# Down-projection matmuls of the first half placed between the up-projection's chunks, in every tile of a fused transformer layer on eight cores

## The chip, the cores and the metric

The kernel runs on the eight cores of one Trainium2 chip. Every core computes one of the eight batch elements, and the cores do not exchange data. The metric is the device time in microseconds of the slowest core. The engines are TensorE (PE), VectorE (DVE), ScalarE (ACT), GpSimd (POOL) and SyncE (SP). Each takes its instructions in order and waits on semaphores that the others raise.

## The reference, cut to what matters

One layer of an encoder: a token mixer (pooling and latent attention, merged by gates), then a gated ConvFFN. The sequence has 4096 tokens plus 16 meta tokens, D_MODEL is 1024, D_FF is 2816.

```python
h = layer_norm(concat(meta, x))
t = token_mixer(h, ...)             # pooling + block-causal attention, gates, w_out
h = layer_norm(ALPHA * h + t)
# conv_ffn
a = h @ w_up                        # 1024 -> 2 * 2816
c = causal depthwise conv of width 3 over the tokens of a, plus bias
gate, up = split(c)
f = (silu(gate) * up) @ w_down      # 2816 -> 1024
out = layer_norm(ALPHA * h + f)     # meta rows dropped
```

## The kernel before

A core walks over its sequence in 8 tiles of 512 tokens (i = 0 to 7). For each tile the work stands in a software pipeline, and every engine's program goes through the same order of tokens:

- front1(i+1): the first projections of the next tile. transposes(i): the normalized rows of tile i are transposed for the up-projection.
- period(i): the FFN of tile i and, inside it, the attention of tile i+1.
- merge(i+1): gates, projections and the output projection of tile i+1, and on VectorE the last normalization of tile i.

`stage_order` writes the order of period(i). The up-projection ("ups") has 22 chunks jc of 128 gate and 128 up channels. A chunk is two groups (br 0 and 1) of 8 matmuls of 512 columns into one PSUM bank each (L592). ScalarE writes the scaled centre tap with its bias (L811), VectorE adds the two other taps (L1101, L1104; the second one empties the bank), adds a halo of four columns (L1110), ScalarE applies SiLU (L817), and VectorE forms the product into the arena (L1118), which is the down-projection's operand. After chunk 1 stands front2(i+1), the queries, keys and values of the next tile. The down-projection ("downs") has two halves of 512 output columns. For every one of the 22 arena blocks kc and the four row blocks s there is one matmul (L608) into the accumulator of s, so 88 matmuls a half. VectorE adds a finished accumulator to the residual (L1136), which empties its bank.

Attention of tile j = i+1 has 8 heads, each with 5 + 4j items: one for the meta keys, 4j blocks of past keys and 4 blocks of its own tile. An item is a score matmul (L501) into bank 2 or 3, an exponential on ScalarE (L766) and a value matmul (L521) into bank 0 or 1, two items behind the score. On own blocks ScalarE also clears a part of the result (L770). After a head VectorE takes a reciprocal (L1029) and normalizes (L1032). The matmuls of attention are dealt out over the downs by a weight per down token: 1 from the fifth down on, 3 at the turn between the halves. The last eight downs stand behind all attention. At set places between stand VectorE's pool sums ("window") and the statistics, normalization and cast of the input of tile i+2 ("xstat", "xnorm", "xcast"; L876 to L915, with POOL computing the inverse deviation between, L1217 and L1220). `residual_l1`, four operations of L895, stands on VectorE behind the last product, ahead of these.

PSUM has eight banks. The ups rotate through all eight; from the first down on, banks 4 to 7 are the down accumulators, 0 and 1 the values, 2 and 3 the scores. Weights come in units of 512 KB through six slots, loaded by SP in the order in which TensorE gives slots back. The last tile has no attention beside it, and its second half runs row block by row block.

In a token `("down", half, kc, s)` TensorE waits for the product of chunk kc where half and s are 0. ScalarE needs a table load when it goes from SiLU to the exponential.

Of the kernel before, what the change touches and what calls it, by code (L numbers as in the profile page):

```python
# [18 lines left out]
NFC = 22  # L19
# [113 lines left out]
def stage_order(i, NT):  # L133


    dense = [("up", jc, br, kc) for jc in range(NFC) for br in range(2) for kc in range(8)]
    dense += [("down", 0, kc, s) for kc in range(NFC) for s in range(4)]
    if i < NT - 1:
        dense += [("down", 1, kc, s) for kc in range(NFC) for s in range(4)]
    else:  # L140
        dense += [("down", 1, kc, s) for s in range(4) for kc in range(NFC)]
    more = i + 1 < NT
    attn = list(attn_order(i + 1)) if more else []
    first, last = 356, len(dense) - 8
    weight = [(3.0 if 440 <= n < 444 else 1.0) if first <= n < last else 0.0 for n in range(len(dense))]
    total = sum(weight)
    marks = {}
    if more:
        marks[2 * 16] = [("front2",)]
        for g in range(4):  # L150
            marks[360 + 28 * g] = [("window", g)]
    if i + 2 < NT:
        for s in range(4):
            marks.setdefault(366 + 34 * s, []).append(("xstat", s))
            marks.setdefault(374 + 34 * s, []).append(("xnorm", s))
            marks.setdefault(396 + 34 * s, []).append(("xcast", s))
    out, credit, a = [], 0.0, 0
    for n, tok in enumerate(dense):
        out += marks.get(n, [])
        out.append(tok)  # L160
        credit += weight[n] * len(attn) / total
        while a < len(attn) and (credit >= a + 1 or n == last):
            out.append(attn[a])
            a += 1
    return out
# [27 lines left out]
def build_once(NT, table, strict):  # L193
# [17 lines left out]
    with st:  # L211
# [113 lines left out]
        def tensor_program(pe):  # L325
# [244 lines left out]
                        done_with((j0, "w", U_WO + 2 * half + q), ("wo", j0, 3, half))  # L570

            def period(i):
                down_bank, wd = {}, {}
                banks.start(0, 8, 2 if i == 0 and NT > 1 else 0)
                for tok in ORDER[i]:
                    if tok == ("down", 0, 0, 0):
                        banks.span(4, 8)
                    if tok[0] == "up":
                        jc, br, kc = tok[1:]
                        if br == 0 and kc == 0:  # L580
# [18 lines left out]
                    elif tok[0] == "down":  # L599
                        half, kc, s = tok[1:]  # L600
                        if kc == 0:
                            down_bank[s] = bank(("res2", i, s, half))
                        if s == 0 and kc % 4 == 0:
                            wd[kc // 4] = unit((i, "w", U_DN + 6 * half + kc // 4))
                        if s == 0 and half == 0:
                            pe.wait_ge(*S.at(("glu", i, kc)))
                        b = down_bank[s]
                        ins = pe.matmul(ps[b][:, :], lhsT=arena[:, kc * T + s * 128:kc * T + (s + 1) * 128],  # L608
                                        rhs=wd[kc // 4][:, (kc % 4) * 512:(kc % 4 + 1) * 512], start=kc == 0, stop=kc == NFC - 1)
                        if kc == NFC - 1:  # L610
                            ins.then_inc(*S.up("pe_downed", ("down", i, s, half)))
                            BK[("down", i, s, half)] = b
                        elif s == 3 and kc % 4 == 3:
                            ins.then_inc(*S.up("pe_downed", ("down4", i, kc, half)))
                            done_with((i, "w", U_DN + 6 * half + kc // 4), ("down4", i, kc, half))
                        if s == 3 and kc == NFC - 1:
                            done_with((i, "w", U_DN + 6 * half + 5), ("down", i, 3, half))
                    elif tok[0] == "front2":
                        front2(i + 1)
                    elif tok[0] == "score":  # L620
                        score(i + 1, tok[1])
                    elif tok[0] == "value":
                        value(i + 1, tok[1])
# [36 lines left out]
        def scalar_program(act):  # L660
# [159 lines left out]
            def period(i):  # L820
                for tok in ORDER[i]:
                    if tok[0] == "up" and tok[3] == 7:
                        jc, br = tok[1], tok[2]
                        convolve(i, jc, br)
                        if br == 0 and jc > 0:
                            silu(i, jc - 1)
                    elif tok == ("down", 0, 0, 3):
                        silu(i, NFC - 1)
                    elif tok[0] == "front2":
                        front2(i + 1)  # L830
                    elif tok[0] == "score":
                        exps(i + 1, tok[1])
                    elif tok[0] == "xstat":
                        if tok[1] == 0:
                            load_rope(i + 2)
# [36 lines left out]
        def vector_program(dve):  # L872
# [248 lines left out]
            def period(i):  # L1121
                for tok in ORDER[i]:
                    if tok[0] == "up" and tok[3] == 7:
                        jc, br = tok[1], tok[2]
                        convolve(i, jc, br)
                        if br == 0 and jc > 0:
                            product(i, jc - 1)
                    elif tok[0] == "down" and tok[2] == 0 and tok[3] == 3 and tok[1] == 0:
                        product(i, NFC - 1)
                        residual_l1(i)  # L1130
                        dve.wait_ge(*S.at(("nrm", "l1", i, 3)))
# [349 lines left out]
```

## Time and profile before

| | us |
|---|---|
| median of 3 runs | 2948.18 |
| lowest and highest run | 2829.94, 3008.71 |
| profiled execution | 2829.65 |
| its span, slowest of 8 cores | 2828.1 |
| its span, fastest of 8 cores | 2807.4 |
| busy: TensorE, VectorE, ScalarE, GpSimd | 2349.6, 1786.7, 1476.8, 255.2 |
| mean granted TensorE clock, as a share of 2.4 GHz | 0.922 |

A busy share is a mean over stages with different limits, so stages have to be read one by one: the ups of a tile, the gap between its last up matmul and the first exponential, and the window in which attention runs beside the downs. Matmuls are pipelined: the mean of one in the profile is its latency, and the distance between starts is what it costs.

### The profile page before, as it was taken

The numbers are of one execution on the slowest core, as the hardware profiler recorded it, in microseconds if no ns is written. First come the engines' busy times: TensorE is split into PE (matmuls) and PEld (weight loads), VectorE is DVE, ScalarE is ACT, GpSimd is POOL, SyncE is SP. The second block draws the span as 40 slices with busy tenths as digits, with TensorE's granted clock in tenths as the row PEclk, the third lists the DMA queues.
The fourth block names the chain that finished last, engine by engine and source line by source line (L and its number), as shares of the span: only waits on it lengthen the run. The fifth ranks groups of instructions, "written<-read, shape, count | busy, mean of one in ns | idle before, by whom it ended". The sixth has DMA issues, their size and how long they took to land.

```text
span 2828.1 us, 42097 instructions; the slowest of 8 cores (2807.4 to 2828.1 us)
## 1 busy us (share of the span) xinstructions
PE 2349.6 (83%) x11008; PEld 993.5 (35%) x11008; DVE 1786.7 (63%) x2499; ACT 1476.8 (52%) x2914; POOL 255.2 (9%) x506
## 2 busy tenths in 40 slices
PE   0442389999989998999899998998989989799796
PEld 0210144434433443344333442334423344233342
DVE  2542257876886787577865686456854478422786
ACT  0241126543665366725585357844578545787151
POOL 1110102211000100010000000010000010000100
PEclk9855699999989998999899998999989999899998
DMA  9999744445534553554355553654534445232542
GB/s 151 160 129 156 121 153 149 129 147 196 173 116 134 201 167 100 170 187 152 104 151 154 171 168 95 154 176 129 174 94 134 147 164 170 77 98 84 179 147 85
DMA packets 127151, 406.04 MB, mean 144 GB/s; under 512 B 15456, under 2 KB 22880, under 8 KB 126064
## 3 DMA queue, kind: packets, MB, share of 16 engines
q1 hardware_dynamic: 100448, 291.55, 34.4%
q0 software_dynamic: 22848, 104.25, 16.8%
q10 hardware_dynamic: 3632, 7.56, 1.1%
q8 instruction: 105, 1.72, 0.3%
q14 instruction: 118, 0.97, 0.1%
HBM read 386.95 MB, written 75.76 MB: 164 GB/s over the span
## 4 chain that ended last, share of the span: by engine, by line
PE 49%; DVE 21%; issue 12%; ACT 7%; DMA 5%; another core or an unknown queue 4%; POOL 1%; DVEq 1%; ACTq 0%; POOLq 0%; SPq 0%
PE ps L351 18%; PE ps L501 8%; PE ps L608 8%; DVE sb_cc L1101 8%; PE ps L521 7%; DVE sb_cc L1104 5%; ACT sb_pt L766 5%; PE ps L565 4%; PE ps L592 3%; DVE sb_rec L1029 2%; DMA sb_wslot<-wtb 2%; DMA sb_consts<-consts 2%; PE ps L363 1%; DVE sb_cn L945 1%
## 5 line engine op out<-in xcount | busy, mean ns | idle before, releaser
L766 ACT ACTIVATE sb_pt<-ps 128x512 bf16<-128x512 f32 (+3 forms) x1216 | 677.1, 562 | 129.3 <-PE ps L501 82.7
L592 PE MATMUL ps<-sb_hTh,sb_wslot 128*128 128x512 bf16 x2816 | 615.1, 379 | 1.6 <-DVE sb_hTh L1093 1.2
L608 PE MATMUL ps<-sb_wslot,sb_arena 128*128 128x512 bf16 x1408 | 504.9, 391 | 36.9 <-DVE sb_cc L1104 32.0
L1029 DVE RECIPROCAL sb_rec<-ps 64x512 f32<-64x512 f32 x64 | 215.0, 3359 | 388.1 <-PE ps L521 387.1
L351 PE MATMUL ps<-sb_hTx,sb_wslot 128*128 128x512 bf16 (+1 forms) x1664 | 409.9, 397 | 23.6 <-ACT sb_hTx L676 20.2
L592 PEld LDWEIGHTS ps<-sb_hTh,sb_wslot 128*128 128x128 bf16 x2816 | 273.9, 98 | 334.0 <-issue 11.7
L501 PE MATMUL ps<-sb_qa,sb_kslot 96*128 96x512 bf16 x896 | 350.7, 392 | 37.6 <-ACT sb_pt L766 23.9
L521 PE MATMUL ps<-sb_pt,sb_kslot 128*128 128x512 bf16 x896 | 345.9, 386 | 0.0
L811 ACT ACTIVATE sb_cc<-ps,sb_consts 128x512 f32<-128x512 f32 x352 | 272.4, 774 | 137.6 <-DVE sb_arena L1118 100.2
L1104 DVE SCALAR_TENSOR_TENSOR sb_cc<-ps,sb_consts,sb_cc 128x510 f32<-128x510 f32 x352 | 263.3, 748 | 38.0 <-DVE sb_cc L1101 1.8
L1101 DVE SCALAR_TENSOR_TENSOR sb_cc<-ps,sb_consts,sb_cc 128x511 f32<-128x511 f32 x352 | 262.7, 746 | 31.7 <-ACT sb_cc L811 31.3
L351 PEld LDWEIGHTS ps<-sb_hTx,sb_wslot 128*128 128x128 bf16 (+1 forms) x1664 | 164.7, 101 | 234.2 <-issue 65.4
L788 ACT ACTIVATE sb_cc<-ps,sb_consts 128x512 f32<-128x512 f32 x128 | 88.0, 688 | 253.2 <-PE ps L351 238.5
L817 ACT ACTIVATE sb_cc<-sb_cc 128x512 f32<-128x512 f32 x176 | 110.9, 630 | 183.2 <-DVE sb_cc L1110 183.1
L608 PEld LDWEIGHTS ps<-sb_wslot,sb_arena 128*128 128x128 bf16 x1408 | 138.0, 99 | 156.9 <-issue 75.0
L501 PEld LDWEIGHTS ps<-sb_qa,sb_kslot 96*128 96x128 bf16 x896 | 87.4, 98 | 270.0 <-issue 251.5
L1217 POOL TENSOR_SCALAR sb_stat<-sb_stat 128x1 f32<-128x1 f32 (+1 forms) x98 | 52.4, 535 | 1205.4 <-DVE sb_stat L879 1203.6
L1043 DVE SCALAR_TENSOR_TENSOR sb_cc<-sb_cc,ps 128x512 f32<-128x512 f32 x128 | 84.7, 683 | 82.7 <-PE ps L351 80.0
L1118 DVE TENSOR_TENSOR sb_arena<-sb_cc 128x512 bf16<-128x512 f32 x176 | 120.0, 682 | 11.6 <-ACT sb_cc L817 11.6
L521 PEld LDWEIGHTS ps<-sb_pt,sb_kslot 128*128 128x128 bf16 x896 | 88.3, 99 | 78.6 <-issue 10.8
L565 PE MATMUL ps<-sb_wslot,sb_arena 128*128 128x512 bf16 x512 | 113.1, 379 | 1.6 <-DVE sb_arena L1050 1.6
L895 DVE SCALAR_TENSOR_TENSOR sb_htm<-sb_htm,sb_stat,sb_lnbc 128x1024 f32<-128x1024 f32 x68 | 85.3, 1281 | 21.3 <-POOL sb_stat L1220 17.1
(154 smaller groups left out, 2259.1 us busy)
## 6 DMA issues: line engine op xcount, KB each, us to landing
sb_wslot<-wtb SPq DMA_DIRECT2D x432, 512.0 KB, 4.0
wtb<-wts POOLq DMA_DIRECT2D x54, 512.0 KB, 50.6
sb_kslot<-kvv SPq DMA_DIRECT2D x96, 256.0 KB, 4.6
sb_kslot<-kvk SPq DMA_DIRECT2D x96, 192.0 KB, 3.8
out<-sb_htm POOLq DMA_DIRECT2D x32, 512.0 KB, 6.0
res<-sb_xr POOLq DMA_DIRECT2D x28, 512.0 KB, 4.8
sb_htm<-res POOLq DMA_DIRECT2D x28, 512.0 KB, 7.4
sb_xr<-x POOLq DMA_DIRECT2D x26, 512.0 KB, 7.0
```

The source lines that it names most:

```text
L351: ins = pe.matmul(ps[b][0:lhsT(i).shape[1], 0:Tt], lhsT=lhsT(i), rhs=rhs(i), start=i == 0, stop=i == n - 1)
L501: pe.matmul(ps[b][0:M, n0:Tt], lhsT=K, rhs=qa[0:96, h * T + n0:h * T + Tt], start=True, stop=True).then_inc(*S.up("pe_scored", ("s", j, k)))
L521: pe.matmul(ps[o][:, n0:Tt], lhsT=V, rhs=pt[k % NP][0:M, n0:Tt], start=first, stop=last).then_inc(*S.up("pe_valued", ("pv", j, k)))
L565: ins = pe.matmul(ps[b][0:R, :], lhsT=mg, rhs=wo[kc // 4][:, (kc % 4) * 512:(kc % 4 + 1) * 512], start=kc == 0, stop=kc == 7)
L592: ins = pe.matmul(ps[b][:, :], lhsT=wu[:, kc * 256 + br * 128:kc * 256 + (br + 1) * 128], rhs=hTh[:, kc * T:(kc + 1) * T], start=kc == 0, ...
L608: ins = pe.matmul(ps[b][:, :], lhsT=arena[:, kc * T + s * 128:kc * T + (s + 1) * 128], rhs=wd[kc // 4][:, (kc % 4) * 512:(kc % 4 + 1) * 51 ...
L766: act.activation(out=p[0:M, n0:Tt], in_=ps[2 + k % 2][0:M, n0:Tt], func=AF.Exp, scale=ATTN_SCALE).then_inc(*S.up("act_exped", sig))
L811: act.activation(out=c[:, 0:T], in_=p[:, :], func=AF.Identity, bias=cst(C_CB + ch), scale=cst(C_CW + 88 + ch)).then_inc(*S.up("act_conv", ...
L1029: dve.reciprocal(out=rec[0:64, 0:Tt], in_=o[64:128, 0:Tt]).then_inc(*S.up("dve_attn", ("rec", j, h)))
L1101: dve.scalar_tensor_tensor(out=c[:, 1:T], in0=p[:, 0:T - 1], scalar=cst(C_CW + 44 + ch), in1=c[:, 1:T], op0=ALU.mult, op1=ALU.add).then_in ...
L1104: dve.scalar_tensor_tensor(out=c[:, 2:T], in0=p[:, 0:T - 2], scalar=cst(C_CW + ch), in1=c[:, 2:T], op0=ALU.mult, op1=ALU.add).then_inc(*S. ...
L1118: dve.tensor_tensor(out=arena[:, jc * T:(jc + 1) * T], in0=cv[d][:, 0:T], in1=cv[4 + d][:, 0:T], op=ALU.mult).then_inc(*S.up("dve_glu", (" ...
```

## The change

In `stage_order`, after each of the chunks 4 to 21 of the ups, four downs of half 0 are put: block kc = jc - 4, all four row blocks. That is 18 blocks, 72 matmuls. The 16 downs that are left of half 0 stand behind the ups, and then half 1 as before. `spot` is the number of tokens up to the last up chunk with its downs (424), `turn` that of the start of half 1 (440). Attention begins four tokens behind `spot` and is dealt out over 92 downs where it was 164, with the same weight of 3 at the turn. The marks of the pool sums and of the input normalization are moved with it and stand closer. Every tile has this order, the last one too.

The banks change with it: the ups rotate through banks 0 to 3 from the first down on (chunk 5), and the down of row block s takes bank 4 + s. A new token `("last",)`, two behind `spot`, is where ScalarE does the SiLU and VectorE the product of the last chunk and `residual_l1`; before, that was at the fourth down.

```diff
 def stage_order(i, NT):
-    dense = [("up", jc, br, kc) for jc in range(NFC) for br in range(2) for kc in range(8)]
-    dense += [("down", 0, kc, s) for kc in range(NFC) for s in range(4)]
+    head = {jc: 1 for jc in range(4, NFC)}
+    dense, k = [], 0
+    for jc in range(NFC):
+        dense += [("up", jc, br, kc) for br in range(2) for kc in range(8)]
+        n = head.get(jc, 0)
+        dense += [("down", 0, kc, s) for kc in range(k, k + n) for s in range(4)]
+        k += n
+    spot = len(dense)
+    dense += [("down", 0, kc, s) for kc in range(k, NFC) for s in range(4)]
+    turn = len(dense)
...
-    first, last = 356, len(dense) - 8
-    weight = [(3.0 if 440 <= n < 444 else 1.0) if first <= n < last else 0.0 for n in range(len(dense))]
+    first, last = spot + 4, len(dense) - 8
+    weight = [(3.0 if turn <= n < turn + 4 else 1.0) if first <= n < last else 0.0 for n in range(len(dense))]
...
-            marks[360 + 28 * g] = [("window", g)]
+            marks[spot + 4 + 20 * g] = [("window", g)]
...
-            marks.setdefault(366 + 34 * s, []).append(("xstat", s))
-            marks.setdefault(374 + 34 * s, []).append(("xnorm", s))
-            marks.setdefault(396 + 34 * s, []).append(("xcast", s))
+            marks.setdefault(spot + 6 + 22 * s, []).append(("xstat", s))
+            marks.setdefault(spot + 12 + 22 * s, []).append(("xnorm", s))
+            marks.setdefault(spot + 22 + 22 * s, []).append(("xcast", s))
+    marks.setdefault(spot + 2, []).insert(0, ("last",))
...
                     if tok == ("down", 0, 0, 0):
-                        banks.span(4, 8)
+                        banks.span(0, 4)
...
                         if kc == 0:
-                            down_bank[s] = bank(("res2", i, s, half))
+                            for key in banks.swap(4 + s, ("res2", i, s, half)):
+                                pe.wait_ge(*S.at(key))
...
-                        b = down_bank[s]
+                        b = 4 + s
...
-                    elif tok == ("down", 0, 0, 3):
+                    elif tok == ("last",):
                         silu(i, NFC - 1)
...
-                    elif tok[0] == "down" and tok[2] == 0 and tok[3] == 3 and tok[1] == 0:
+                    elif tok[0] == "last":
                         product(i, NFC - 1)
                         residual_l1(i)
```

## Rows read from the trace of the kernel before

**Rows 1.** The page's head.

```profile
span 2828.1 us, 42097 instructions; the slowest of 8 cores (2807.4 to 2828.1 us)
```

**Rows 2.** Costliest groups: busy, mean ns of one, idle before and its releaser.

```profile
L766 ACT ACTIVATE sb_pt<-ps 128x512 bf16<-128x512 f32 (+3 forms) x1216 | 677.1, 562 | 129.3 <-PE ps L501 82.7
L592 PE MATMUL ps<-sb_hTh,sb_wslot 128*128 128x512 bf16 x2816 | 615.1, 379 | 1.6 <-DVE sb_hTh L1093 1.2
```

**Rows 3.** Stages of tiles 0, 1, 2, 6, 7: busy time and count by engine.

```profile
core 7: us, PE busy (x) PEld busy (x) DVE busy (x) ACT busy (x) POOL busy (x), PEclk, DMA share, GB/s
...
527.10:535.50 8.40, 3.44 (x11) 0.72 (x8) 6.92 (x12) 4.07 (x7) 2.40 (x8) 0.74 0.12 33
535.50:612.00 76.50, 71.13 (x312) 29.34 (x312) 66.65 (x66) 46.13 (x106) 9.47 (x15) 0.92 0.54 162
...
986.40:1078.00 91.60, 87.21 (x394) 38.38 (x392) 77.85 (x127) 56.42 (x120) 1.80 (x2) 0.98 0.48 158
1078.00:1094.00 16.00, 3.98 (x9) 0.70 (x7) 13.76 (x24) 8.44 (x16) 1.36 (x4) 0.59 0.05 17
1094.00:1201.00 107.00, 101.50 (x442) 39.70 (x442) 67.06 (x66) 83.90 (x171) 9.45 (x15) 0.97 0.52 149
...
2421.80:2604.00 182.20, 173.26 (x698) 62.48 (x699) 46.73 (x41) 157.68 (x297) 0.00 (x0) 0.97 0.36 94
...
2763.10:2810.00 46.90, 41.25 (x176) 17.68 (x176) 32.09 (x47) 6.86 (x10) 2.21 (x5) 0.93 0.24 79
```

**Rows 4.** VectorE by line in 1030 to 1070 us, tile 2's ups.

```profile
L1104 DVE SCALAR_TENSOR_TENSOR sb_cc<-ps,sb_consts,sb_cc 128x510 f32<-128x510 f32 x20 | 15.0, 748 | 2.4 <-DVE sb_cc L1101 0.5
...
L1118 DVE TENSOR_TENSOR sb_arena<-sb_cc 128x512 bf16<-128x512 f32 x10 | 6.8, 681 | 0.0
```

**Rows 5.** Timeline, tile 6's window: start, length, three scores, one down matmul.

```profile
2522.47 0.38 PE L501 MATMUL ps<-sb_qa,sb_kslot 96*128 96x512 bf16 x1
...
2523.09 0.38 PE L501 MATMUL ps<-sb_qa,sb_kslot 96*128 96x512 bf16 x1
...
2523.52 0.38 PE L608 MATMUL ps<-sb_wslot,sb_arena 128*128 128x512 bf16 x1
2523.74 0.38 PE L501 MATMUL ps<-sb_qa,sb_kslot 96*128 96x512 bf16 x1
```

**Rows 6.** Timeline of PE, tile 2's window: two scores, two downs between.

```profile
1126.09 0.38 PE L501 MATMUL ps<-sb_qa,sb_kslot 96*128 96x512 bf16 x1
...
1126.95 0.38 PE L501 MATMUL ps<-sb_qa,sb_kslot 96*128 96x512 bf16 x1
```

**Rows 7.** Timeline, the last tile's first up groups and the first bank emptied.

```profile
2685.91 6.42 PE L592 MATMUL ps<-sb_hTh,sb_wslot 128*128 128x512 bf16 x29 [1.16 <-DVE sb_hTh L1093]
...
2689.74 0.75 DVE L1104 SCALAR_TENSOR_TENSOR sb_cc<-ps,sb_consts,sb_cc 128x510 f32<-128x510 f32 x1
```

**Rows 8.** Timeline of all engines, end of tile 2's gap.

```profile
1090.90 0.75 DVE L1104 SCALAR_TENSOR_TENSOR sb_cc<-ps,sb_consts,sb_cc 128x510 f32<-128x510 f32 x1
...
1092.72 1.28 ACT L766 ACT_TABLE_LOAD   x1
...
1094.02 1.06 ACT L766 ACTIVATE sb_pt<-ps 16x512 bf16<-16x512 f32 x2
```

**Rows 9.** Timeline of DVE, start of tile 2's window.

```profile
1093.42 4.89 DVE L895 SCALAR_TENSOR_TENSOR sb_htm<-sb_htm,sb_stat,sb_lnbc 128x1024 f32<-128x1024 f32 x4
...
1104.35 1.29 DVE L895 SCALAR_TENSOR_TENSOR sb_xr<-sb_xr,sb_stat,sb_lnbc 128x1024 f32<-128x1024 f32 x1 [0.90 <-POOL sb_stat L1220]
```

**Rows 10.** VectorE by line in 534.89 to 615.1 us, tile 0's window.

```profile
L1029 DVE RECIPROCAL sb_rec<-ps 64x512 f32<-64x512 f32 x8 | 26.9, 3359 | 4.5 <-PE ps L521 4.4
```

**Rows 11.** VectorE by line in 792 to 901 us, tile 1's window.

```profile
L1029 DVE RECIPROCAL sb_rec<-ps 64x512 f32<-64x512 f32 x8 | 26.9, 3359 | 13.2 <-PE ps L521 13.1
...
L876 DVE BATCH_NORM_STATS2 sb_stat<-sb_xr 128x6 f32<-128x512 f32 x4 | 2.8, 690 | 3.5 <-DMA sb_xr<-x 3.5
```

**Rows 12.** Stages at both ends of tile 2's window; columns as in rows 3.

```profile
1198.50:1203.60 5.10, 1.35 (x5) 0.32 (x4) 4.96 (x6) 2.17 (x4) 0.00 (x0) 1.00 0.56 204
1203.60:1207.00 3.40, 3.40 (x9) 1.20 (x8) 0.27 (x1) 0.42 (x2) 0.00 (x0) 0.51 0.00 0
...
1094.00:1101.20 7.20, 6.45 (x15) 2.02 (x16) 6.78 (x9) 3.46 (x7) 0.00 (x0) 0.50 0.00 0
```

More of the change, by code:

```diff
@@ L572, in period @@
             def period(i):
-                down_bank, wd = {}, {}
+                wd = {}
                 banks.start(0, 8, 2 if i == 0 and NT > 1 else 0)
```

## The prediction

> **What bounds the kernel now.** I read the page's head first [rows 1], then the costliest groups [rows 2], then a table of stages [rows 3], and inside the stages single lines. The cores' spans lie within 21 us, so one core stands for all. The groups show no single owner: the up-projection's matmuls (L592) hardly ever wait, and the exponentials (L766) wait for TensorE only about a tenth of a microsecond each. So what counts is who sets the pace in each stage.
>
> Three stages matter per tile, and the table has them for tile 2 (its ups, the gap, its attention window) as rows 986.4, 1078.0 and 1094.0 [rows 3].
> - Ups: 394 matmuls in 91.6 us at clock 0.98; TensorE is busy 87.2 us, the rest being the queries and keys of the next tile inside it (front2). This stage is TensorE's. VectorE runs behind: 10 chunks take it 40 us, 4.0 us each [rows 4], against 16 matmuls x 0.2165 = 3.46 us. (0.2165 us is the spacing: 40 us hold about 185 of them; the "mean" of 379 ns is pipelined latency.) Eight PSUM banks let it fall behind.
> - Gap, 16.0 us from the last up matmul to the first exponential: TensorE is busy 3.98 us at clock 0.59. The scores need PSUM banks that VectorE's convolution has yet to empty.
> - Window: attention of the next tile beside the downs, 442 matmuls in 107 us.
>
> In the window three paces compete for one attention item (a score, an exponential, a value). In tile 6's window scores start 0.62 us apart where no down matmul stands between and 0.65 us apart with one [rows 5]: the first is ScalarE's pace, the second 3 x 0.2165. In tile 2's window with two downs between it is 0.86 us, 4 x 0.2165 [rows 6]. So a second down per item costs 0.22 us, the first only 0.03 us: late windows are already ScalarE's. Tile 6's window bears that out: 182.2 us, TensorE 173 us "busy" only by latency, ScalarE 157.7 us busy.
>
> **The change, part by part.** No work is added or removed. The 88 down matmuls of half 0 are split: four follow each of chunks 4 to 21 (72 in all), 16 stay in front of half 1. SP's weight loads follow the order of use; each down unit holds one of six slots for four chunks, and no weight stall shows in the ups (TensorE is at its spacing there), so I cost the new load order at nothing; without that cover one late 512 KB unit would cost some microseconds.
>
> Ups: +72 x 0.2165 = +15.6 us in each tile. A chunk becomes 4.33 us of TensorE, over VectorE's 4.0, so the lag melts and the gap shrinks. What is left of the gap: a group without backlog is emptied 2.7 us after its last matmul (in the last tile the first eight matmuls end at about 2687.8, L1104 starts 2689.74 and takes 0.75) [rows 7]; from the end of the last L1104 (1091.65) to the first exponential (1094.02), through halo, SiLU and a 1.28 us table load, pass 2.4 us [rows 8]. Gap after: 5.1 us. The first exponential therefore moves by 15.6 - (16.0 - 5.1) = +4.7 us in tiles 1 to 6. In tile 0 the gap is only 8.4 us (527.1 to 535.5) [rows 3], as TensorE does the meta columns too in these ups and runs less ahead: 15.6 - (8.4 - 5.1) = +12.3 us.
>
> Windows: 92 downs instead of 164 share the time with n attention items. Each head has 5 items (meta and own blocks) held by ScalarE's extra zeroing, so only the 4j "past" items per head gain, j the tile attended. Downs per item fall from 164/n to 92/n.
> - Tile 1 (j=2, n=104): 1.58 to 0.88. 64 past items x 0.58 = 37 lose a second down at 0.22: 8.0, and 0.2 from the rest: -8.2 us.
> - Tile 2 (n=136): 1.21 to 0.68. 96 x 0.21 to 0.24, about 23 x 0.22 = 5.0, and 31 x 0.03 = 0.9: -5.9 us.
> - Tiles 3 to 6 (n=168 to 264): only first downs go, 55 to 61 x 0.03: -1.8, -1.9, -1.9, -2.0 us.
> - Tile 0 (n=72): VectorE owns it, busy 66.65 of 76.5 us [rows 3]. Of its idle time only 4.4 us waits for TensorE [rows 10]; the rest (POOL, its own latencies) stays. At most -4.4, I take -2. For tile 1 the same reading gives 13.1 us of waiting for TensorE and 3.5 us for x's transfer [rows 11], so its -8.2 fits.
>
> The turn to half 1 now stands 12 downs into the window, with 12 of 100 shares of the attention issued, instead of halfway. Half 1 needs banks that VectorE empties (L1136), and VectorE has in front of that the four L895 of the residual (4.9 us), a pool sum, and a statistics and normalization of x with a POOL round trip: 12.2 us from 1093.42 to 1105.6 [rows 9], so about 17 us after the last up (2.7 + 1.8 + 12.2) plus 0.7 for the first bank. TensorE gets there after 5.1 us plus 12% of the items at some 0.67 us (13.5 us in tile 1, 16 in tile 2): stall 3.8 us in tile 1, 1.5 in tile 2, none later; tile 0's is inside VectorE's chain. Behind the waiting matmul stand scores, so ScalarE waits too.
>
> Clock: the gap of 16 us leaves the clock at the 1.2 GHz level (0.50) into the window's first 7 us, where 15 matmuls at twice 0.2165 us cost 3.2 us more [rows 12]; some of that lies under ScalarE, so 2.7 us per window at most. The new gap still holds about 3 us of idle TensorE. A like idle stretch at a window's end (TensorE busy 1.35 of 5.1 us) is followed by 3.4 us at 0.51 (same rows). So I take back half, -1.4 us per window for tiles 1 to 6, bounds 0 and -2.7. The Trainium skill (TensorE: Matmul & The Clock Gate, Part 1: The HAM clock gate) says that half rate is the default and that activity releases it; the rows on the dip agree. Taken alone, the rule for a TensorE kept busy would give the full 2.7 per window, 8 us less in the sum than mine.
>
> Tile 7 has no attention. Before, 46.9 us from its last up to the last downs [rows 3]. After, half 1 may start once VectorE has emptied half 0 behind the four L895: 2.7 + 1.8 + 4.9 + 1.0 = 10.4 us, then 88 x 0.2165 = 19.1: 29.5, plus the 15.6 moved ahead = 45.1. The wait of some 5 us may cost up to 3 us of clock: +1 us, bounds -1.5 and +3.
>
> Sum: tile 0 +12.3 - 2 = +10.3; tile 1 +4.7 - 8.2 - 1.4 + 3.8 = -1.1; tile 2 +4.7 - 5.9 - 1.4 + 1.5 = -1.1; tiles 3 to 6 +4.7 - 1.8 to 2.0 - 1.4, together +5.6; tile 7 +1. Total +14.7 us on the profiled execution's 2829.65 us (span 2828.1): 2844 us. That execution stands at the fastest of the three runs (2829.94); their median is 2948.18, 4% above, for which no stage of this profile has a cause. My figure is to be compared with 2829.9.
>
> **Rivals.**
> - Faster, the windows are TensorE's. Then each of seven windows sheds all 15.6 us: 2829.65 + 12.3 + 6 x 4.7 - 109 + 1 = 2762 us. For it: TensorE's busy share in the windows, 95%. Against it: the 0.62 and 0.65 us spacings. Chance 5%.
> - Slower, four banks in a ring. From chunk 5 on the ups rotate through banks 0 to 3 alone, the other four being the downs' accumulators. TensorE comes back to a bank some 6 us after filling it; VectorE empties it after 2.7 us without backlog, about 4 at chunk 4. It decides once VectorE's chunk costs over 4.33 us; 0.3 us more than that on 144 chunks, with the +14.7, is 2%. At 4.73 us the time is 2844 + 58 = 2902 us. Against it: VectorE's 4.0 us [rows 4], and it has nothing else in the ups but front2. Chance 5%.
> - Slower, the clock. The ups plus 72 matmuls are 424 x 0.2165 = 92 us of unbroken TensorE per tile, 734 us in all. If that density cost 4% of the clock the time would be 2844 + 29 = 2873, and from 6% it is past 2%. Against it: tile 2's ups run at 0.98 today with TensorE nearly full [rows 3]. Chance 3%. The page named above (Seeing it yourself) warns of this: with three cores of a die in dense matmuls the die is taken to "13/16 clock". By that figure the estimate would be 734 x 3/13 = 169 us more, 3013 us; no stage of this trace shows such a clock.
>
> **How the numbers follow.** My forecast, a small change with more in the ups than the windows give back, has 87%; faster 5%; slower 8%. (2%, 57 us, is about what a measurement of this kernel can tell from no change.) Bounds of the sum: low, windows 2 us better each in tiles 3 to 6 (-8), full clock (-8), no stall at the turn (-5.3), tile 0 at -4.4 (-2.4), tile 7 (-2.5), rounded with some slack: 2812. High: no clock regained (+8.4), late windows give nothing (+7.6), tile 1 held by VectorE and x's transfer (+6), tile 0 without gain (+2), tile 7 (+2), half a microsecond at chunk 4 in eight tiles (+4): 2873. These two hold 8 in 10.
>
> **What would show it.** Ups 107 us in tiles 1 to 6, about 115 in tile 0, with VectorE's chunks now spaced by TensorE at 4.33 us. The gap down from 16 to about 5 us, the table load in it. Late windows only 2 to 5 us shorter; the spacing of scores 0.62 us nearly throughout; tile 0's window VectorE's. A wait of L608 for L1136 early in the windows of tiles 0 to 2. I am wrong if late windows shorten by 8 us or more, if the ups exceed 110 us, or if the clock in the ups falls below 0.95.

## Result and profile after

The changed kernel takes 2851.8 us (median of 21 runs), the kernel before 2837.5 us (21 runs). The ratio is 1.0066, 95% interval 1.0042 to 1.0090: slower by 12 to 25 us, clear of zero and well within 2%. The forecast was +14.7 us on the profiled execution. In some executions of either kernel the cores of one die show a mean granted clock of about 0.8 and times of up to 3090 us; the medians still hold a few of these, the ratios none, which is also why the first three runs of before had so high a median.

The page's head and its costliest group, the changed kernel:

```profile
span 2850.0 us, 42097 instructions; the slowest of 8 cores (2827.7 to 2850.0 us)
...
L776 ACT ACTIVATE sb_pt<-ps 128x512 bf16<-128x512 f32 (+3 forms) x1216 | 672.0, 562 | 112.0 <-PE ps L510 69.2
```

Lines L501, L592, L608, L766 and L1136 of the kernel before are L510, L601, L618, L776 and L1146 here. The exponentials are as many and as long as before [rows 2]. ScalarE's wait ahead of the exponentials fell from 129.3 to 112.0 us only. The stages, by columns and tiles as in [rows 3]:

```profile
546.50:551.90 5.40, 3.22 (x14) 0.99 (x11) 4.19 (x8) 2.72 (x4) 1.37 (x4) 1.00 0.39 110
551.90:623.80 71.90, 60.19 (x230) 22.57 (x231) 62.86 (x64) 44.09 (x104) 10.57 (x15) 0.86 0.41 120
...
1004.10:1110.40 106.30, 101.92 (x462) 45.23 (x461) 88.14 (x143) 63.66 (x132) 1.80 (x2) 0.98 0.49 154
1110.40:1115.80 5.40, 2.88 (x13) 0.90 (x10) 4.19 (x8) 2.73 (x4) 1.36 (x4) 0.96 0.31 97
1115.80:1210.90 95.10, 88.74 (x359) 31.51 (x359) 63.45 (x64) 82.05 (x168) 11.63 (x15) 0.97 0.60 128
...
2447.20:2623.10 175.90, 164.05 (x616) 56.21 (x616) 45.30 (x40) 157.60 (x295) 0.00 (x0) 0.98 0.33 84
```

Tile 2's ups hold 68 matmuls more by this count (72 with those at the edge) and take 106.3 instead of 91.6 us. The gap is 5.4 instead of 16.0 us, the window 95.1 instead of 102.0 (107 in the row of before, which runs on to 1201.0). Tile 0's window got only 0.9 us shorter, although some 70 matmuls are gone from it: its row of before runs 4.5 us past the last exponential, and up to there it holds 299, against 230 now. Tile 6's has 72 fewer too (688 in its 180.0 us before, 616 now), and gained 4 us.

The end of tile 2's gap (timeline of TensorE), to be laid beside [rows 8]:

```profile
1113.63 0.38 PE L510 MATMUL ps<-sb_qa,sb_kslot 96*128 96x512 bf16 x1 [0.94 <-DVE sb_cc L1114]
1113.85 0.38 PE L618 MATMUL ps<-sb_wslot,sb_arena 128*128 128x512 bf16 x1
1116.59 0.58 PE L510 MATMUL ps<-sb_qa,sb_kslot 96*128 96x512 bf16 x1 [2.36 <-ACT sb_pt L776]
```

Behind the last up TensorE has ten downs and two scores, and then waits 2.36 us for the first exponential, which stands behind the last SiLU and the table load. When it resumes, a matmul takes 0.58 instead of 0.38 us. The clock around that point (stages, columns as above; first a row of before, then two of the changed kernel):

```profile
1080.80:1101.20 20.40, 9.76 (x21) 2.62 (x22) 18.11 (x27) 10.41 (x19) 1.36 (x4) 0.50 0.00 0
...
1110.40:1115.40 5.00, 2.88 (x13) 0.90 (x10) 3.79 (x8) 2.33 (x4) 1.28 (x4) 1.00 0.33 105
1115.40:1122.20 6.80, 5.61 (x13) 1.84 (x14) 6.38 (x8) 3.90 (x7) 0.08 (x1) 0.50 0.35 85
```

Before, 20.4 us at half rate ran through the gap and 7.2 us into the window. That long stretch is gone, but a new one of 6.8 us begins 0.5 us ahead of the window's first exponential. Of tile 2's window 6.4 us are at half rate, before 7.0 (medians over cores).

**By tile.** From the traces of both kernels, each value the median over the six cores whose traces hold every up matmul: from a tile's first up matmul to the first exponential, from there to the end of the last exponential (window), and from the first up to the end of the last L1136 or L1146 (period). In us:

| tile | to first exp., before, after | forecast, measured | window before, after | forecast, measured | period before, after | forecast, measured |
|---|---|---|---|---|---|---|
| 0 | 107.5, 120.2 | +12.3, +12.7 | 72.0, 71.1 | -2, -0.9 | 187.2, 198.8 | +10.3, +11.6 |
| 1 | 106.8, 111.8 | +4.7, +5.0 | 84.4, 79.3 | -5.8, -5.1 | 198.7, 198.6 | -1.1, -0.1 |
| 2 | 107.7, 111.7 | +4.7, +4.0 | 101.9, 95.1 | -5.8, -6.8 | 217.4, 214.7 | -1.1, -2.7 |
| 3 | 108.0, 112.1 | +4.7, +4.1 | 117.9, 115.2 | -3.2, -2.7 | 233.5, 234.6 | +1.5, +1.1 |
| 4 | 107.3, 111.7 | +4.7, +4.4 | 138.4, 134.9 | -3.3, -3.5 | 253.3, 254.2 | +1.4, +0.9 |
| 5 | 108.4, 111.7 | +4.7, +3.3 | 158.3, 156.1 | -3.3, -2.2 | 274.2, 275.8 | +1.4, +1.6 |
| 6 | 107.7, 111.1 | +4.7, +3.4 | 180.0, 175.6 | -3.4, -4.4 | 295.2, 294.1 | +1.3, -1.1 |
| 7 | | | | | 124.8, 125.6 | +1, +0.8 |

The periods add up to 1784.2 us before and 1796.4 after (medians of the sums): +12.2. What stands outside them (the start up to the first up, the merges, the end) has the same instructions in both kernels and sums to 1036.2 and 1041.2 us in these two profiles; over all kernels of this study it lies between 1033 and 1045 us, with the start alone from 418.5 to 429.4, without a relation to the order of the periods. So the periods hold 12.2 us of the 18.7 us that the ratio gives; the other 6.5 lie outside them or within what executions differ by, and no run here places them.

### The profile page after: what moved, and what is told of

It is laid out like the page before. It is cut to its first block, busy times and chain, and to the rows that moved or that the text cites. A ratio compares the mean times of both kernels' runs of the same rounds, so it can differ in the third digit from the quotient of the medians.

```text
span 2850.0 us, 42097 instructions; the slowest of 8 cores (2827.7 to 2850.0 us)
## 1 busy us (share of the span) xinstructions
PE 2394.5 (84%) x11008; PEld 1001.1 (35%) x11008; DVE 1793.3 (63%) x2499; ACT 1484.0 (52%) x2914; POOL 256.1 (9%) x506
## 4 chain that ended last, share of the span: by engine, by line
PE 59%; ACT 13%; DVE 10%; issue 7%; DMA 6%; another core or an unknown queue 4%; POOL 1%; ACTq 1%; DVEq 0%; POOLq 0%; SPq 0%
PE ps L601 19%; PE ps L360 17%; ACT sb_pt L776 11%; PE ps L618 7%; PE ps L510 6%; PE ps L530 4%; DMA sb_wslot<-wtb 4%; PE ps L574 3%; DVE sb_rec L1039 2%; DMA sb_consts<-consts 2%; DVE sb_cc L1111 1%; PE ps L372 1%; DVE sb_cn L955 1%; PE ps L452 1%
## 5 line engine op out<-in xcount | busy, mean ns | idle before, releaser
L776 ACT ACTIVATE sb_pt<-ps 128x512 bf16<-128x512 f32 (+3 forms) x1216 | 672.0, 562 | 112.0 <-PE ps L510 69.2
L601 PE MATMUL ps<-sb_hTh,sb_wslot 128*128 128x512 bf16 x2816 | 634.4, 380 | 1.2 <-DVE sb_hTh L1103 1.2
L618 PE MATMUL ps<-sb_wslot,sb_arena 128*128 128x512 bf16 x1408 | 444.4, 388 | 12.3 <-DVE sb_htm L1146 9.0
L510 PE MATMUL ps<-sb_qa,sb_kslot 96*128 96x512 bf16 x896 | 351.7, 393 | 49.7 <-ACT sb_pt L776 33.0
L601 PEld LDWEIGHTS ps<-sb_hTh,sb_wslot 128*128 128x128 bf16 x2816 | 274.4, 98 | 333.0 <-issue 10.6
L510 PEld LDWEIGHTS ps<-sb_qa,sb_kslot 96*128 96x128 bf16 x896 | 87.9, 98 | 317.2 <-issue 310.5
L618 PEld LDWEIGHTS ps<-sb_wslot,sb_arena 128*128 128x128 bf16 x1408 | 138.9, 99 | 136.7 <-issue 35.8
L814 ACT ACTIVATE sb_halo<-ps 128x2 f32<-128x2 f32 x308 | 52.2, 169 | 247.6 <-PE ps L601 247.3
L1227 POOL TENSOR_SCALAR sb_stat<-sb_stat 128x1 f32<-128x1 f32 (+1 forms) x98 | 59.7, 609 | 1253.3 <-DVE sb_stat L889 1251.5
L1128 DVE TENSOR_TENSOR sb_arena<-sb_cc 128x512 bf16<-128x512 f32 x176 | 120.1, 682 | 11.6 <-ACT sb_cc L827 11.6
L574 PE MATMUL ps<-sb_wslot,sb_arena 128*128 128x512 bf16 x512 | 113.1, 379 | 1.6 <-DVE sb_arena L1060 1.6
L360 PE MATMUL ps<-sb_hTm,sb_wslot 128*128 128x16 bf16 (+1 forms) x208 | 9.3, 171 | 124.5 <-DVE sb_kslot L1053 75.9
```

Source lines behind the costliest of these rows:

```text
L360: ins = pe.matmul(ps[b][0:lhsT(i).shape[1], 0:Tt], lhsT=lhsT(i), rhs=rhs(i), start=i == 0, stop=i == n - 1)
L510: pe.matmul(ps[b][0:M, n0:Tt], lhsT=K, rhs=qa[0:96, h * T + n0:h * T + Tt], start=True, stop=True).then_inc(*S.up("pe_scored", ("s", j, k)))
L574: ins = pe.matmul(ps[b][0:R, :], lhsT=mg, rhs=wo[kc // 4][:, (kc % 4) * 512:(kc % 4 + 1) * 512], start=kc == 0, stop=kc == 7)
L601: ins = pe.matmul(ps[b][:, :], lhsT=wu[:, kc * 256 + br * 128:kc * 256 + (br + 1) * 128], rhs=hTh[:, kc * T:(kc + 1) * T], start=kc == 0, ...
L776: act.activation(out=p[0:M, n0:Tt], in_=ps[2 + k % 2][0:M, n0:Tt], func=AF.Exp, scale=ATTN_SCALE).then_inc(*S.up("act_exped", sig))
L1128: dve.tensor_tensor(out=arena[:, jc * T:(jc + 1) * T], in0=cv[d][:, 0:T], in1=cv[4 + d][:, 0:T], op=ALU.mult).then_inc(*S.up("dve_glu", (" ...
```

## Experiments

The rivals to "what tiles 0 to 7 lose in the ups is not given back, since the windows are not TensorE's" were: the four banks, an evenly spread cost of each moved matmul, the clock, and TensorE as the windows' owner. Where windows or periods are given below without a fence, they are the same medians over cores as above.

**The banks alone.** The order of before, with the change's banks:

```diff
-                    if tok == ("down", 0, 0, 0):
-                        banks.span(4, 8)
+                    if tok == ("up", 5, 0, 0):
+                        banks.span(0, 4)
...
-                            down_bank[s] = bank(("res2", i, s, half))
+                            for key in banks.swap(4 + s, ("res2", i, s, half)):
+                                pe.wait_ge(*S.at(key))
```

> The order of before, with only the banks of the change: from chunk 5 on the ups rotate through banks 0 to 3, and the downs hold 4 to 7. If the four-bank ring costs nothing by itself, TensorE merely waits inside the ups for VectorE instead of in the gap: ups of tile 2 grow from 91.6 to about 102 us, the gap shrinks from 16.0 to about 5.4 us, the first exponential stays about 107.6 us behind the tile's first up, windows stay within 1 us, and the time is 2829 us within 8 (ratio to before 0.997 to 1.003). If the ring is what makes the changed kernel slower, VectorE's chunks come more than 4.0 us apart here, the first exponential comes 3 us or more later in every tile, and the ratio is 1.006 or more.

Ratio 1.0001 (0.9987 to 1.0016). Tile 2 on core 3, stages:

```profile
985.30:1084.60 99.30, 91.43 (x394) 36.47 (x393) 84.80 (x139) 60.88 (x130) 1.80 (x2) 0.98 0.46 146
1084.60:1093.00 8.40, 2.39 (x9) 0.58 (x6) 6.92 (x12) 4.09 (x7) 1.36 (x4) 0.79 0.09 31
1093.00:1194.80 101.80, 98.78 (x431) 38.65 (x431) 63.43 (x64) 82.36 (x167) 9.45 (x15) 0.97 0.60 144
```

TensorE stops inside the ups (99.3 us) and not behind them (gap 8.4): together 107.7 us, as before. The ring costs nothing, and the time to the first exponential is VectorE's in the kernel before. Nor did 10 us less of half rate in the gap help: 7 us of the window are still at half rate, and it stays 101.9 us.

**48 matmuls, not 72.**

```diff
-    head = {jc: 1 for jc in range(4, NFC)}
+    head = {jc: 1 for jc in range(4, NFC) if jc % 3}
```

(with the marks of pool sums and x spread over the longer rest: steps 22 and 26).

> Four downs follow only 12 of the chunks 4 to 20 (those not divisible by 3): 48 matmuls move, not 72. My theory: VectorE's lag at the end of the ups, 13.6 us less the 3.1 us that no order avoids, is room for about 48 matmuls of 0.2165 us, and the other 24 of the change push the first exponential 4.9 us back. So here the first exponential comes within 1 us of before in tiles 1 to 6 (107.6 us behind the first up), and about 7 us later in tile 0. Windows: tiles 1 and 2 4 to 6 us shorter than before, tiles 3 to 6 1 to 3 us shorter, tile 7 about 4 us shorter in all. Time about 2815 us, ratio to before 0.995. The rival, that each moved matmul costs or gives the same whatever their number, has two thirds of the change's loss: ratio 1.0044.

Ratio 1.0002 (0.9988 to 1.0015), so a miss by 0.5% in the sum, while its first half held: the first exponential comes after 107.6, 107.7, 108.4, 107.4, 106.7 and 107.7 us in tiles 1 to 6, where before has 106.8 to 108.4, and after 115.9 in tile 0. The lag has room for 48. The windows are 84.6, 99.8, 117.2, 137.7, 157.0 and 176.9 us: the late ones 0.7 to 3.1 shorter, as expected, but tile 1's not at all and tile 2's 2.1. Tile 0's grew to 74.8. In tiles 0 and 1, 23.9 and 16.5 us of the window are at half rate, before 12.8 and 6.5, and that is where their gain went: cores of this run with 10.2 us at half rate in tile 1's window take 82.5 us for it, those with 17.1 take 85.1. Tile 7 is 5.5 us shorter.

**Tile 0 as before.**

```diff
-    head = {jc: 1 for jc in range(4, NFC)}
+    head = {jc: 1 for jc in range(4, NFC) if i > 0}
```

(and tile 0's marks at their old places).

> The changed kernel with tile 0 alone back in the order of before (its ups still take banks 0 to 3 and its downs 4 to 7). My theory: two thirds or more of the loss is tile 0's, since its ups are TensorE's already and its window is VectorE's, so its period goes from 199.6 back to about 187 us; the rest stays. Ratio to before 1.002, 12 us less than the changed kernel. The rival, a loss spread evenly over the tiles (a clock or weight-loading effect), gives 2 us less: ratio 1.006.

Ratio 1.0005 (0.9990 to 1.0021): 0.6% less than the changed kernel, with tile 0's period at 187.4 and all others within 1 us of the changed kernel's. The loss is tile 0's, and nothing of it is passed on to tile 1 (198.1 us).

**Few downs in the windows.** The changed kernel with

```diff
+                        if half == 1 and i < NT - 1 and 1 <= kc <= 20 and not (s == 3 and kc % 4 == 3):
+                            continue
```

> The changed kernel, with 75 of the 88 down matmuls of half 1 left out in tiles 0 to 6, so the down-projection's second half is incomplete. It asks whom the attention windows belong to. If ScalarE sets the pace in tiles 3 to 6 and VectorE in tile 0, removing 75 x 0.2165 = 16.2 us of TensorE work gives at most 2 to 4 us per window: tile 6 from 175.9 to 172 or more, tile 3 from 115.1 to 111, tile 0 from 71.9 to 70 or more; tiles 1 and 2 lose 3 to 8 us. If TensorE sets it, each window loses 13 us or more (tile 6 to 162, tile 3 to 101).

It leaves out 75 of the 88 downs of half 1 in tiles 0 to 6, and it is slower, not faster: 2864.0 us in its one run. Tiles 0 and 6 on core 5, stages:

```profile
543.80:615.20 71.40, 53.14 (x159) 16.89 (x159) 61.92 (x62) 43.73 (x103) 10.56 (x15) 0.74 0.43 121
...
2452.40:2631.20 178.80, 161.56 (x545) 52.91 (x545) 45.29 (x40) 155.94 (x295) 0.00 (x0) 0.94 0.29 83
```

With 71 matmuls fewer in each, tile 0's window on this core is 0.5 us shorter than in the changed kernel and tile 6's 2.9 us longer; the medians are 69.8, 80.6, 96.5, 117.8, 138.9, 158.5 and 180.4 us. So the windows are not TensorE's. That they grew was in neither theory. What changed is the clock: the time at half rate within tile 6's window rose from 4.8 to 26.5 us, in tiles 3 to 5 from 6 to about 20. TensorE, which now waits some 0.2 us in most items, fell to 1.2 GHz several times in a window. There (at 2502 us on core 5, for one) the starts of two matmuls lie 0.43 us apart, so that an item of a score and a value takes 0.86 us, where it takes 0.64 at the full clock with an exponential of 0.60. On the cores of this run tile 6's window is 177.1 us with 13.7 us at half rate and 180.4 with 26.6, 0.26 us per us. By that, an estimate, the 21.7 us more at half rate cost 5.5 us, and account for the 4.8 by which the window grew.

**Halved exponentials, on both kernels.**

```diff
-                act.activation(out=p[0:M, n0:Tt], in_=ps[2 + k % 2][0:M, n0:Tt], func=AF.Exp, ...)
+                act.activation(out=p[0:M, n0:(n0 + Tt) // 2], in_=ps[2 + k % 2][0:M, n0:(n0 + Tt) // 2], func=AF.Exp, ...)
```

(the three `pt` buffers are set to one at the start.)

> The kernel before, with each exponential of attention done on the first half of its columns only (so the attention's values are not the reference's). It is the base for the same edit on the changed kernel. A full exponential takes 0.60 us and one of 256 columns 0.38 us, so ScalarE's pace of 0.62 us per item falls below TensorE's 0.57 to 0.65. If late windows are ScalarE's, tile 6's window shortens from 180.0 to about 150 us, where TensorE's 668 matmul spacings (2 x 264 + 164 - 24) of 0.2165 end; tile 0's, VectorE's, stays near 72. If they were TensorE's already, tile 6's window stays within 5 us of 180.

> The changed kernel with the same halved exponentials. My theory: once ScalarE is out of the way, the 72 matmuls that left the window are worth their 15.6 us each in tiles 2 to 6 (tile 6's window about 16 us shorter than with the order of before, near 134), against 4 us of later start; tile 0 still loses 12 us. So the change then makes the kernel faster: ratio of this kernel to the one before with halved exponentials about 0.985. If the windows' owner is not what spoils the gain, this pair differs as the full kernels do: ratio about 1.006. A third outcome, that a TensorE with less to do loses clock in the windows as in the run with few downs, lies between: window of tile 6 over 140 us and half-rate stretches in it.

Ratios to the kernel before 0.9820 (0.9790 to 0.9849) with the old order and 0.9753 (0.9734 to 0.9772) with the new one. So among themselves the changed order is now 0.7% faster; with full exponentials it was 0.7% slower. The sign turns with ScalarE's load, as expected; the size is half of what was expected. Tile 6's window on core 1, with the old order and then with the new:

```profile
2371.10:2530.10 159.00, 156.55 (x688) 63.39 (x689) 45.41 (x40) 105.36 (x296) 0.00 (x0) 0.98 0.39 105
```

```profile
2378.80:2531.60 152.80, 149.20 (x616) 56.44 (x616) 45.28 (x40) 105.25 (x295) 0.00 (x0) 0.98 0.36 96
```

The old order's window is nearly TensorE's: 688 spacings of 0.2165 us are 149 of its 159 us. Neither engine fills the new one: 616 spacings are 133 us, ScalarE is busy 105. With two score banks an exponential, the score that takes its bank and the next exponential form a chain, and 264 items in 152.8 us are 0.58 us each. That the chain is what limits here is inferred from the two being free; no run varied the banks of the scores. The windows of tiles 1 to 6 differ by 8.7, 11.1, 10.4, 11.8, 7.7 and 6.2 us between the orders, where full exponentials give 5.1, 6.8, 2.7, 3.5, 2.2 and 4.4; tile 0's by 1.2.

**x behind the turn.** The changed kernel with

```diff
-            marks.setdefault(spot + 6 + 22 * s, []).append(("xstat", s))
-            marks.setdefault(spot + 12 + 22 * s, []).append(("xnorm", s))
-            marks.setdefault(spot + 22 + 22 * s, []).append(("xcast", s))
+            marks.setdefault(spot + 17 + 19 * s, []).append(("xstat", s))
+            marks.setdefault(spot + 21 + 19 * s, []).append(("xnorm", s))
+            marks.setdefault(spot + 31 + 19 * s, []).append(("xcast", s))
```

> The changed kernel with the statistics, normalization and cast of x moved behind the turn between the halves (11, 9 and 9 downs later for the first row block, 3 less between row blocks). My prediction had TensorE wait 3.8 us in tile 1 and 1.5 us in tile 2 at the turn for VectorE, which does that work first; the profile of the changed kernel shows 3.1 us in tile 0, 1.2 in tile 1, none in tile 2. If the turn's wait costs what was predicted, tile 1's period shortens by 3 us or more; if it is what the profile shows, by about 1, and the dips of the clock behind the turn in tiles 0, 1 and 4 go: each is worth up to 2 us.

Time 2853.4 us in its one run, no less than the changed kernel's. Windows of tiles 0 and 1 shrink from 71.1 and 79.3 to 67.3 and 76.6 us (over the cores 75.5 to 82.0 in tile 1), their half-rate stretches from 20.5 and 13.1 to 15.3 and 6.4. TensorE's wait for L1146 at the turn, 3.1 and 1.2 us in tiles 0 and 1 of the changed kernel, is gone. Tile 1's period gains 1.8 us, while over the cores it lies between 193.2 and 202.4; tile 0's stays at 198.6, and the periods of tiles 2, 3 and 6 are 0.9, 0.8 and 3.1 us longer. So the wait at the turn is real and small, and moving the work on x in every tile gains nothing in the sum.

**Halved reciprocals.** The changed kernel with

```diff
-                dve.reciprocal(out=rec[0:64, 0:Tt], in_=o[64:128, 0:Tt])
+                dve.reciprocal(out=rec[0:64, 0:Tt // 2], in_=o[64:128, 0:Tt // 2])
```

> The changed kernel with VectorE's reciprocal done on the first half of its columns (the second half of each head's result is wrong). It takes 8 x 1.68 = 13.4 us of VectorE work from every window. If tile 0's window is VectorE's, it shortens from 71.9 to about 60 us, tile 1's from 79.3 to about 74, and the windows of tiles 3 to 6 stay within 1 us. If TensorE or ScalarE sets tile 0's pace, it stays above 69.

Tile 0's window falls from 71.1 to 65.3 us, half of the 12 expected; tile 1's stays at 79.3, tiles 3 to 5 within 0.1, and tile 6's is 1.8 us longer, with 9.7 us at half rate instead of 4.8. VectorE has a hand in tile 0's window and none in tile 1's: 13.4 us less of its work are worth 5.8 there, of which a part is the clock's, as the half-rate time in tile 0's window fell from 20.5 to 13.7 us. Tile 0's window on core 0:

```profile
549.40:613.60 64.20, 57.09 (x231) 21.62 (x231) 52.24 (x64) 44.08 (x104) 10.56 (x15) 0.89 0.45 135
```

All three engines are short of full here; VectorE's 52 of 64 us, the turn and the clock share the window.

**48 matmuls, tile 0 as before.**

```diff
+    head = {jc: 1 for jc in range(4, NFC) if i > 0 and jc % 3}
```

(with the marks placed to match).

> 48 matmuls moved in tiles 1 to 7 and none in tile 0, which keeps the order of before. By the sums over the profile of the run with 48 moved everywhere (periods of 199.4, 215.5, 233.2, 252.6, 271.2, 292.1 and 119.3 us against 198.7, 217.4, 233.5, 253.3, 274.2, 295.2 and 124.8 before), tiles 1 to 7 together are 14 us shorter than before and tile 0 is equal: about 2819 us, ratio 0.995. If tile 0's loss were only passed on (its late inputs hidden work of tile 1), tile 1 gets longer here and the ratio stays at 1.000.

Ratio 0.9958 (0.9938 to 0.9977), for 0.995 expected. The periods of tiles 1 to 7 together are 10.5 us shorter than before, by the sum of all eight, where 14 were expected; tile 1's is 200.2 us, 0.8 more than in the run with 48 everywhere, so hardly anything of tile 0's loss had been made good there.

**The gap filled.** As the last, and in tiles 3 to 6

```diff
+    pre, post = 12 if i > 2 and i + 1 < NT else 4, 12 if i > 2 and i + 1 < NT else 0
+    first, last = spot + pre + post, len(dense) - 8
...
+        if pre + post > 4 and n == spot + pre and attn:
+            credit += 2
```

> As fit_tile0_old, and in tiles 3 to 6 the gap is filled: 12 downs, two scores, 12 downs, and then the attention dealt out over the rest. It tells what the half-rate stretch of 6.8 us at the head of every window is worth. My theory: it is started by some 3 us in which TensorE waits for ScalarE's SiLU and table load, and it makes the first items cost 1.28 instead of 0.65 us. With the wait filled, the dip is gone in tiles 3 to 6, the window is about 3 us shorter in each, ratio 0.991. If the dip stays, as VectorE's banks and not missing work hold TensorE, or if it does not cost, the windows differ by less than 1 us and the ratio is that of fit_tile0_old.

Ratio 0.9924 (0.9911 to 0.9937). Gap and window of tile 3 on core 1, without and with the filling:

```profile
1393.50:1399.50 6.00, 2.07 (x9) 0.51 (x6) 4.44 (x8) 2.99 (x5) 1.36 (x4) 1.00 0.33 104
1399.50:1518.30 118.80, 111.03 (x447) 40.10 (x448) 63.24 (x64) 100.73 (x200) 8.36 (x15) 0.96 0.46 125
```

```profile
1390.10:1396.40 6.30, 5.64 (x26) 2.36 (x25) 4.74 (x8) 2.97 (x5) 1.36 (x4) 1.00 0.39 121
1396.40:1510.50 114.10, 106.08 (x432) 37.28 (x429) 63.08 (x64) 99.93 (x200) 10.54 (x15) 1.00 0.46 129
```

TensorE is busy 5.64 of the gap's 6.3 us where it was 2.07 of 6.0, and the window's clock is 1.00. The windows of tiles 3 to 6 went from 117.8, 137.6, 157.5 and 176.2 to 114.1, 135.5, 153.4 and 173.6 us: -3.7, -2.1, -4.1 and -2.6. The half-rate time in them went from 7.7, 6.8, 10.2 and 5.5 us to 0, 6.8, 0 and 0. In tile 4 it is the same, as a stretch of 6.8 us begins 34 us into the window there, so the 2.1 us of tile 4 are not the clock's but come from the rest of the edit (24 downs ahead of the deal where there were 4, and two scores early).

**The best order per tile.**

```diff
+    head = {jc: 1 for jc in range(4, NFC) if i in (1, 2) or i > 2 and jc % 3}
```

with the filled gap, and tile 1's x behind the turn.

> The best order for each tile, as the runs suggest: tile 0 as before, tiles 1 and 2 with all 72 matmuls moved (tile 1 with the work on x behind the turn), tiles 3 to 7 with 48, and the filled gap in tiles 3 to 6. By the medians of the periods tile 1 gains 2.6 us and tile 2 0.8 us on filled_fit: about 3 us less than that kernel, ratio 0.990 if the filling works, 0.994 if not.

2808.9 us, ratio 0.9911 (0.9897 to 0.9925): faster than both kernels, by 25 us than the one before. Its periods sum to 1757.3 us against 1784.2.

This run also prices the half-rate stretch. In tile 4 its order is that of the run before, and most of its cores have no such stretch there. Tile 4's window on core 1, with the stretch (gap filled) and without it (best order):

```profile
1713.60:1849.20 135.60, 128.40 (x495) 43.97 (x492) 63.27 (x64) 116.74 (x232) 10.53 (x15) 0.97 0.42 122
```

```profile
1708.20:1841.00 132.80, 125.51 (x495) 43.39 (x492) 63.30 (x64) 116.98 (x232) 10.54 (x15) 1.00 0.46 125
```

The same instructions take 2.8 us longer with 6.8 us at half rate, 0.4 us per us. The cores of the run with 48 matmuls and tile 0 as before agree: tile 5's window is 155.5 us with 5.1 us at half rate and 157.6 with 10.2. By this price the clock covers the gains of tiles 3, 5 and 6 in the filled gap to within 1 us.

## Why the prediction was right or wrong

- **No net gain, a small loss: right.** 2844 was forecast, +14.7 us on the profiled execution; measured are 2851.8 us, and +12 to +25 us by the ratio; the periods show +12.2. The 7.8 us between the two times are the base: the median of before, over 21 runs, is 7.8 us above the profiled execution too. The median of the three runs known beforehand would have made the forecast look like a gain; it was stated against 2829.9. The change stays within 2%, and the loss is clear of noise. That the sum came out is in part luck, as the next points show.
- **Ups and gap: right.** 107 us in tiles 1 to 6 and 115 in tile 0 were said, 106.3 (107.4 in tile 1) and 114.8 came; gap 5.4 for 5.1 us. The first exponential moves by 3.3 to 5.0 us for 4.7.
- **Tile 0: right in kind, short in size.** +10.3 forecast, +11.6 measured, and putting tile 0 back removes it. Its window gave 0.9 us for the 2 forecast. I had taken VectorE as the owner; halving the reciprocals gave 5.8 of 13.4 us, so it owns at most about half. TensorE, with less to do, was at half rate for 20.5 us of the window, before 12.8, and the clock term had left tile 0 out. In the run with 48 matmuls cores with 17.1 and 23.9 us at half rate there take 72.9 and 74.8 us, 0.28 us per us, so the 7.7 us more cost some 2 us, an estimate.
- **Clock: the step that failed.** The prediction took back 1.4 us per window in tiles 1 to 6, 8.4 us of the sum, because a gap of 5 us would leave half of the half-rate stretch of a gap of 16 us. The measured half-rate time in these six windows is 13.1, 6.4, 6.1, 6.3, 6.6 and 4.8 us against 6.5, 7.0, 6.4, 7.3, 6.7 and 10.5: together 43.3 against 44.4, and by 0.4 us per us that returns 0.4 us in place of 8.4. What it had wrong is the path, not the price, since the 2.7 us for a whole stretch is close to the 2.8 that tile 4 shows in the last run. The shorter gap did end the 20.4 us at half rate, but the window pays only for what runs into it, and the new wait of 2.36 us ahead of the first exponential was followed by a new stretch of 6.8 us. Tile 1 has a second one and lost by it, tile 6 has less than before and gained. That filling the wait removes the stretch at the window's head, and that a stretch of 6.8 us costs 2.8 us, is shown. The Trainium skill (TensorE: Matmul & The Clock Gate, Part 1: The HAM clock gate) says that activity releases the clock. The trace agrees: TensorE busy 2.88 of 5.0 us is followed by 0.50, busy 5.64 of 6.3 us by 1.00. The full 2.7 us a window, by the rule for a TensorE kept busy, came only with the filled gap, and in tiles 3, 5 and 6 alone.
- **Windows: the sum right by luck.** Tiles 1 to 6 gained 24.7 us for 24.8 forecast, by errors that cancel. The forecast is 21.7 us for the downs, 8.4 for the clock, less 5.3 for the turn. Measured, the clock is 0.4 and the turn 1.2, so the downs gave 25.5 us, an estimate by 0.4 us per us at half rate: 8.9, 6.6, 2.6, 3.1, 2.2 and 2.1 us by tile, where 8.2, 5.9, 1.8, 1.9, 1.9 and 2.0 were said (the working for tiles 3 to 6, 55 to 61 times 0.03, gives 1.7 to 1.8, which is 0.6 us less in the sum). That late windows are ScalarE's, and so give little, is right. The 0.65 and 0.62 us were read at undisturbed pairs of scores; that two or three downs in a row leave ScalarE short for longer would explain the rest, and no run separates it.
- **The turn: real, smaller.** 3.8 and 1.5 us were said for tiles 1 and 2, and the profile has 3.1 us in tile 0, 1.2 in tile 1 and none in tile 2. Taking its cause away gave tile 1's period 1.8 us. Put at 5.3 us in the sum, it measured 1.2 in these two tiles; tile 0's 3.1 us stand in no term, as the prediction placed them inside VectorE's chain.
- **Tile 7: right**, +0.8 for +1. Moving 48 shows what was left there: -5.5 us.
- **Rivals.** Windows that are TensorE's fall with the few downs: 16.2 us of its work less shortened no window by more than 1.3 us, and with the clock's part set aside (0.26 to 0.4 us per us at half rate, an estimate) tile 6's by 1 to 4 us. The ring falls with the banks alone. The clock in the ups stayed at 0.98 for 106.3 us of nearly unbroken matmuls. The 13/16 clock of which the Trainium skill warns (the same page, Seeing it yourself) did not appear in the profile of the changed kernel, and the ratio holds no 169 us more. A granted clock of 0.81 does stand in one trace, that of the run with 48 matmuls, for 37.5 us of core 2, but ahead of tile 0.

## What to carry to other kernels

Before you move work out of a stage, ask which engine ends that stage and whether the place it goes to has a real hole. Here the hole was VectorE's lag, 10.5 us in tiles 1 to 6 and 3 us in tile 0, so 48 matmuls were free and 72 were not; in tile 0, by the same reckoning, only about 14 would be, which no run tried. One order for all tiles gave back in tile 0 all that an order by tile gains elsewhere. A short wait of TensorE right ahead of a stage with small dependent steps cost twice here, once as a wait and once as a half-rate stretch in that stage; ready work placed into it made the windows 2.1 to 4.1 us shorter.

## What the runs showed that I had not expected

- Taking 75 matmuls out of each window made those of tiles 1 to 6 longer (tile 6 from 175.6 to 180.4 us), by way of the clock: half-rate time in it 4.8 to 26.5 us.
- With exponentials of 256 columns the changed order's late window left both TensorE and ScalarE short of full, and stopped at 0.58 us an item.
- The same 495 matmuls of tile 4's window took 132.8 us at the full clock and 135.6 with 6.8 us at half rate.
- 2.36 us of waiting, behind a gap in which TensorE was busy 2.88 of 5.0 us, were followed by 6.8 us at 1.2 GHz.
- Eight banks or four made no difference to the time when VectorE set the pace (ratio 1.0001); TensorE's wait only moved into the ups.
